# Mixers of a two-layer decoder trunk: second key choice in pieces around the stick sums, high parts behind the exponentials, branch order pooling, stick, attention

**Trace summary.** The page is one execution under the profiler, slowest core; times in us unless marked ns, Lnnn a source line. Parts: engine busy times, 40 slices in busy tenths (PEclk is TensorE's granted clock), DMA queues, the critical chain, the costliest instruction groups (busy, mean ns, idle before and its releaser), DMA issues.

```text
span 1330.5 us, 17989 instructions
## 1 busy us (share of the span) xinstructions
PE 1153.8 (87%) x6966; PEld 1029.7 (77%) x6967; DVE 813.3 (61%) x934; ACT 661.5 (50%) x715; POOL 254.4 (19%) x202
## 2 busy tenths in 40 slices
PE   2689887969898898599898966999979999999996
PEld 2679786858886798499797855889958787887885
DVE  5693727454665657630722554674546979779796
ACT  2425455233332314433565153564537777877774
POOL 0568436220000000187644120000000000000000
PEclk9979889989899998689998975999989999999998
DMA  9796345164577667454323150875648989889892
GB/s 338 233 354 222 129 176 205 61 222 164 204 280 286 219 230 278 137 169 149 127 97 110 64 189 2 284 270 166 199 134 315 343 294 330 317 305 340 298 329 83
DMA packets 142173, 287.87 MB, mean 216 GB/s; under 512 B 9988, under 2 KB 69532, under 8 KB 141852
## 3 DMA queue, kind: packets, MB, share of 16 engines
q1 hardware_dynamic: 138716, 285.60, 61.5%
q0 software_dynamic: 304, 1.05, 0.3%
q10 hardware_dynamic: 3088, 0.28, 0.2%
HBM read 285.86 MB, written 1.05 MB: 216 GB/s over the span
## 4 chain that ended last, share of the span: by engine, by line
PE 61%; DVE 15%; DMA 14%; ACT 5%; issue 4%; SPq 1%; POOL 0%; DVEq 0%; ACTq 0%
PE ps L746 59%; DMA ring<-in_w_gate_moe 4%; DMA ring<-in_w_gate_dense 3%; DMA ring<-in_w_in 3%; DVE acc L1586 2%; DVE wl L579 1%; DMA ring<-in_w_ada 1%; ACT wh L1273 1%; DMA ring<-in_w_down_dense 1%; DVE xn L1642 1%; DVE top L1641 1%; ACT whx L1273 1%; DVE xn L1637 1%; DVE x L1722 1%; DVE big L1715 1%
## 5 line engine op out<-in xcount | busy, mean ns | idle before, releaser
L1273 ACT ACTIVATE wh<-ring 128x2048 fp32r<-128x2048 f32 (+2 forms) x138 | 252.0, 1833 | 230.4 <-DMA ring<-in_w_in 67.2
L579 POOL TENSOR_TENSOR wl<-ring,wh 128x512 fp32r<-128x512 f32 (+1 forms) x192 | 248.5, 1326 | 519.1 <-ACT wh L1273 488.4
L746 PE MATMUL ps<-hTh,wl 128*128 128x256 f32 x976 | 277.9, 285 | 0.0
L579 DVE TENSOR_TENSOR wl<-ring,whx 128x2048 fp32r<-128x2048 f32 (+2 forms) x90 | 181.9, 2048 | 95.1 <-ACT whx L1273 95.1
L579 DVE TENSOR_TENSOR wl<-ring,wh 128x2048 fp32r<-128x2048 f32 (+1 forms) x90 | 193.0, 2168 | 65.3 <-ACT wh L1273 65.0
L746 PE MATMUL ps<-hTh,wh 128*128 128x256 f32 x760 | 218.7, 288 | 2.5 <-DVE hTl L1566 1.7
L746 PE MATMUL ps<-hTl,wh 128*128 128x256 f32 x760 | 215.2, 283 | 0.0
L1273 ACT ACTIVATE whx<-ring 128x2048 fp32r<-128x2048 f32 (+2 forms) x90 | 154.1, 1722 | 105.5 <-DMA ring<-in_w_gate_dense 59.0
L746 PEld LDWEIGHTS ps<-hTh,wl 128*128 128x128 f32 x976 | 191.3, 196 | 0.0
L746 PEld LDWEIGHTS ps<-hTh,wh 128*128 128x128 f32 x760 | 148.1, 195 | 6.8 <-issue 5.9
L746 PEld LDWEIGHTS ps<-hTl,wh 128*128 128x128 f32 x760 | 147.5, 194 | 0.1
(11 more groups left out here) (243 smaller groups left out, 2054.1 us busy)
## 6 DMA issues: line engine op xcount, KB each, us to landing
ring<-in_w_ada SPq DMA_DIRECT2D x48, 1024.0 KB, 6.6
ring<-in_w_down_moe SPq DMA_DIRECT2D x40, 1024.0 KB, 4.9
ring<-in_w_in SPq DMA_DIRECT2D x38, 1024.0 KB, 5.3
ring<-in_w_gate_moe SPq DMA_DIRECT2D x32, 1024.0 KB, 7.6
ring<-in_w_up_moe SPq DMA_DIRECT2D x32, 1024.0 KB, 6.0
ring<-in_w_gate_moe SPq DMA_DIRECT2D x16, 768.0 KB, 4.4
ring<-in_w_up_moe SPq DMA_DIRECT2D x16, 768.0 KB, 4.4
ring<-in_w_down_dense SPq DMA_DIRECT2D x10, 1024.0 KB, 7.4
```

The lines of the kernel that those rows point to most:

```text
L579: last = eng.tensor_tensor(low_of(key)[:, c], ring[:, slot(key), c], high_of(key)[:, c].bitcast(F32), ALU.subtract)
L746: return pe.matmul(o, a, b, start=start, stop=stop, **kw)
L1273: act.activation(high_of(key), ring[:, slot(key), 0:width(key)], ACT.Copy).then_inc(high, 1)
```

**Starting point.**

- median of 3 runs: 1328.78 us (1326.69 to 1329.27)
- profiled execution: 1332.32 us, span 1330.5 us
- granted TensorE clock, mean: 0.925 of full speed
- PE busy: 1153.8 us (87%)
- DVE busy: 813.3 us (61%)
- ACT busy: 661.5 us (50%)
- POOL busy: 254.4 us (19%)
- chain that ended last: PE 61%, DVE 15%, DMA 14%, ACT 5%, issue 4%
- mixer of layer 0, middle to end: about 95 to 300 us of the span
- mixer of layer 1, middle to end: about 590 to 795 us of the span

**Computes.**

```python
def hybrid_mixer(h, ...):
    proj = h @ w_in            # q_a, lat, k_rope, q_idx, k_idx, w_idx, u_pool, q_c, k_c, v_c, gates
    ...
    y_a = dsa_attention(q_a, k_a, v_a, q_idx, k_idx, w_idx).reshape(b, l, A_WIDTH)   # 384 wide
    y_b = multiscale_pool(u_pool, w_pool, pool_scale)                                # 256 wide
    y_c = stick_breaking_attention(...).reshape(b, l, C_WIDTH)                       # 256 wide
    g_a, g_b, g_c = jnp.split(jax.nn.sigmoid(gates), N_BRANCHES, axis=-1)
    merged = g_a * (y_a @ w_br_a) + g_b * (y_b @ w_br_b) + g_c * (y_c @ w_br_c)
    return merged @ w_out

# in dsa_attention, for each block of 128 queries:
    score = jnp.einsum('bqh,bqhk->bqk', w, jax.nn.relu(s))
    score = jnp.where(causal[None], score, -jnp.inf)
    _, idx = lax.top_k(score, k_sel)                  # k_sel = 64

# in stick_breaking_attention:
    log_keep = jnp.where(mask, jax.nn.log_sigmoid(-z), 0.0)
    within = jnp.einsum('bhqnj,js->bhqns', blk, later)
    a = jnp.where(mask, jnp.exp(jax.nn.log_sigmoid(z) + after), 0.0)

# each layer:
    y = hybrid_mixer(h, ...)
    x = x + gt1 * rmsnorm(y, norm_gains[layer, 1])
    h = rmsnorm(x, norm_gains[layer, 2]) * (1.0 + sc2) + sh2
    y = swiglu(h, ...) if layer % 2 == 0 else moe_swiglu(h, ...)
    x = x + gt2 * rmsnorm(y, norm_gains[layer, 3])
```

**Patch.** The order of work on the engines changes in four places; the arithmetic and the operations stay. VectorE takes the scores of the second tile, then the positive part of stick head 0, three rounds of the choice, the stick's softplus, and then the other five rounds and the mask; in layer 0 a modulation sum goes ahead of the second tile's scores. ScalarE takes the high part of a weight tile behind the stick's exponentials in slots 11 to 18. TensorE does the branch products in the order pooling, stick, attention, with the weighing of the second tile's values between the first two, in other PSUM banks; the loads of the branch weights follow that order, and the gates are added in it. Last, half 1 of the first gate tile of the channel part is split, on ScalarE and VectorE, after the residual and the norm and no longer ahead of them.

```diff
--- before.py
+++ after.py
@@ -191,6 +191,8 @@
     LOWER_PER = {w: sum(w in lower_by((kind, "moe", ch, h)) for kind, ch, h in ORDER) for w in LOWERS}
 
     SOFTMAX = (15, 17)
+    BRANCH_BANKS = [(0, 2, 3, 1), (5, 6, 7, 4), (0, 2, 3, 1)]
+    BRANCHES = (1, 2, 0)
 
     JOBS = []
     def job(bank, *key):
@@ -243,14 +245,16 @@
                 for kt in range(2):
                     for half in range(2):
                         job(4 + 2 * kt + half, "pT", l, 1, kt, half)
-        job(2, "av", l, 1)
-        for i in range(3):
+        for m in range(4):
+            job(BRANCH_BANKS[0][m], "br", l, 0, m)
+        job(4, "av", l, 1)
+        for i in (1, 2):
             for m in range(4):
-                job(4 + m if i != 1 else m, "br", l, i, m)
+                job(BRANCH_BANKS[i][m], "br", l, i, m)
         for b in range(4):
-            job(b, "y", l, b)
+            job(4 + b, "y", l, b)
         for j in range(4):
-            job(4 + j, "hT", l, j)
+            job(j, "hT", l, j)
         if l == 1:
             job(2, "route", l)
             job(2, "count", l)
@@ -424,7 +428,7 @@
         low = {w: sem("weights_low_parts_by_" + w) for w in ("vector", "gpsimd")}
         hT_high = sem("h_high_parts")
         hT_low = sem("h_low_parts")
-        br_used = sem("first_branch_weights_used")
+        br_used = sem("first_rows_of_attention_branch_used")
         merged_raw = sem("merged_unsplit")
         merged_high = sem("merged_high_parts")
         merged = sem("merged")
@@ -522,10 +526,10 @@
                 eng.wait_ge(acc_done, sums_to(l, j, key[3]))
             elif kind == "in":
                 wait_full(eng, "in", l, j)
-            elif kind == "br" and j == 0:
+            elif kind == "br" and j == 2:
                 eng.wait_ge(br_used, l + 1)
             elif kind == "br":
-                wait_full(eng, "br", l, j - 1, 3)
+                wait_full(eng, "br", l, min(j, 2), 3)
             elif kind == "out" and j < 3:
                 eng.wait_ge(out_used, 3 * l + j + 1)
             elif kind == "out":
@@ -656,7 +660,7 @@
                 elif kind == "in":
                     d = columns(s, w_in[l], *W_IN_SLOTS[j])
                 elif kind == "br":
-                    m, r0, k = [(w_br_a, 0, 2), (w_br_a, 2 * P, 1), (w_br_b, 0, 2), (w_br_c, 0, 2)][j]
+                    m, r0, k = [(w_br_b, 0, 2), (w_br_c, 0, 2), (w_br_a, 0, 2), (w_br_a, 2 * P, 1)][j]
                     d = rows(s, m[l], r0, k)
                 elif kind == "out":
                     d = rows(s, w_out[l], 2 * P * j, 2)
@@ -1149,17 +1153,18 @@
                         logits(l, 1)
                     if j == SOFTMAX[1] + 2:
                         turn_probabilities(l, 1)
-                weigh_values(l, 1)
-
-
-                for t in range(TT):
-                    wait_read(pe, "av", l, t)
-                wait_read(pe, "yb", l)
-                wait_read(pe, "yc", l, 1)
-                branches = [[(("br", l, 0), 2, 0, yaT[:, 0, :]), (("br", l, 0), 2, 1, yaT[:, 1, :]), (("br", l, 1), 1, 0, yaT[:, 2, :])],
-                            [(("br", l, 2), 2, k, ybT[:, k, :]) for k in range(2)],
-                            [(("br", l, 3), 2, k, ycT[:, k, :]) for k in range(2)]]
+                branches = [[(("br", l, 0), 2, k, ybT[:, k, :]) for k in range(2)],
+                            [(("br", l, 1), 2, k, ycT[:, k, :]) for k in range(2)],
+                            [(("br", l, 2), 2, 0, yaT[:, 0, :]), (("br", l, 2), 2, 1, yaT[:, 1, :]), (("br", l, 3), 1, 0, yaT[:, 2, :])]]
                 for i, parts in enumerate(branches):
+                    if i == 0:
+                        wait_read(pe, "yb", l)
+                    if i == 1:
+                        weigh_values(l, 1)
+                        wait_read(pe, "yc", l, 1)
+                    if i == 2:
+                        for t in range(TT):
+                            wait_read(pe, "av", l, t)
                     for n_part, (key, n, k, y) in enumerate(parts):
                         first, final = n_part == 0, n_part == len(parts) - 1
                         wait_loaded(pe, key)
@@ -1172,7 +1177,7 @@
                                           first and half == 0, final and half == 1, skip_group_check=True)
                             if final:
                                 last.then_inc(full_of("br", l, i, m), 1)
-                        if key[2] == 0 and k == 1:
+                        if key[2] == 2 and k == 1:
                             last.then_inc(br_used, 1)
 
                 for b in range(4):
@@ -1184,10 +1189,10 @@
                     for b in range(4):
                         t, half = b // 2, b % 2
                         for k in range(2):
-                            last = mm3(ps[:, b, :], tokens(2 * j + k, slice(t * P, (t + 1) * P)),
+                            last = mm3(ps[:, 4 + b, :], tokens(2 * j + k, slice(t * P, (t + 1) * P)),
                                        [x[:, k, half * 512:(half + 1) * 512] for x in w], j == 0 and k == 0, j == 3 and k == 1)
                         if j == 3:
-                            last.then_inc(full[b], 1)
+                            last.then_inc(full[4 + b], 1)
                     if j < 3:
                         last.then_inc(out_used, 1)
 
@@ -1400,7 +1405,7 @@
                         copy_out(key, vc[:, :, :], pairs(b))
                     else:
                         copy_out(key, gT[:, 2 * (j - 8):2 * (j - 8) + 2, :], pairs(b))
-                    if j < NIN - 1:
+                    if j < 11:
                         high_after(key)
                     if j == 7:
                         act.wait_ge(small_loaded, SMALL + 16)
@@ -1444,6 +1449,8 @@
                         act.wait_ge(stick_abs, HC * l + h + 1)
                         link(act.activation(s, s, ACT.Exp, scale=-1.0))
                         act.activation(s, s, ACT.Ln, bias=1.0).then_inc(stick_log, 1)
+                    if 11 <= j < NIN - 1:
+                        high_after(key)
 
                     for t in range(TT):
                         if j == SOFTMAX[0] + 2 and t == 0:
@@ -1465,18 +1472,19 @@
                 for m in range(4):
                     act.wait_ge(merged_raw, 4 * l + m + 1)
                     act.activation(hTh[:, 2 * m:2 * m + 2, :].rearrange("p a t -> p (a t)"), mraw[:, m % 2, :], ACT.Copy).then_inc(merged_high, 1)
-                for j in range(3):
+                for j in range(2):
                     high_after(("out", l, j))
 
                 for t in range(TT):
                     wait_full(act, "y", l, 2 * t)
                     wait_full(act, "y", l, 2 * t + 1)
-                    squares(5 * l + 2, t, ps[:, 2 * t:2 * t + 2, :].rearrange("p a b -> p (a b)"), xn[:, t, :])
+                    squares(5 * l + 2, t, ps[:, 4 + 2 * t:6 + 2 * t, :].rearrange("p a b -> p (a b)"), xn[:, t, :])
                     root(5 * l + 2, t)
                 for t in range(TT):
                     act.wait_ge(x_added, TT * 2 * l + t + 1)
                     squares(5 * l + 3, t, x[:, t, :], xn[:, t, :])
                     root(5 * l + 3, t)
+                high_after(("out", l, 2))
                 act.wait_ge(mod_ready, 2 * l + 2)
                 modulate("hT", l, 1)
                 high_after(("out", l, 3))
@@ -1623,10 +1631,10 @@
             def heads_view(c0, n, w=HEAD):
                 return natP[:, :, c0:c0 + n * w].rearrange("p t (h c) -> p t h c", h=n)
 
-            def choose(l, t):
+            def choose_scores(l, t):
 
                 nk = P * (t + 1)
-                s, tk = score[:, t, 0:nk], take[:, t, 0:nk]
+                s = score[:, t, 0:nk]
                 for i, h in enumerate((0, 1, 2, 3)):
                     wait_read(dve, "idx", l, t, h % 2)
                     r = relu_at(t, h % 2)[:, (h // 2) * nk:(h // 2 + 1) * nk]
@@ -1637,20 +1645,33 @@
                         link(dve.scalar_tensor_tensor(out=s, in0=r, scalar=w, in1=s, op0=ALU.mult, op1=ALU.add))
                 diag = score[:, t, nk - P:nk]
                 link(dve.tensor_tensor(diag, diag, const("not_causal"), ALU.add))
-                for _ in range(TOPK // 8):
+
+            def choose_best(l, t, times):
+
+                s = score[:, t, 0:P * (t + 1)]
+                for _ in range(times):
                     link(dve.max(top8[:, :], s))
                     link(dve.match_replace(s, top8[:, :], s, TAKEN))
+
+            def choose_mask(l, t):
+
+                nk = P * (t + 1)
+                s, tk = score[:, t, 0:nk], take[:, t, 0:nk]
                 link(dve.tensor_scalar(tk, s, TAKEN, None, ALU.is_equal))
                 diag = take[:, t, nk - P:nk]
                 link(dve.tensor_tensor(diag, diag, const("causal"), ALU.mult))
                 link(dve.tensor_scalar(tk, tk, -FAR, FAR, ALU.mult, ALU.add))
 
-            def stick(l, h):
+            def stick_positive(l, h):
 
                 dve.wait_ge(stick_abs, HC * l + h + 1)
```

(50 more changed lines are left out.)

**Outcome.** Change in run time: -2.9%.

| | before | after |
|---|---|---|
| median | 1329.03 us (1326.69 to 1334.77, 4 runs) | 1292.55 us (1291.35 to 1294.74, 4 runs) |
| profiled execution | 1332.32 us, span 1330.5 | 1292.73 us, span 1290.9 |
| granted TensorE clock, mean | 0.925 | 0.94 |
| PE busy | 1153.8 us | 1133.0 us |

The kernel became faster by 36.5 us; the ratio is 0.9706, 95% interval 0.9676 to 0.9735. TensorE has the same number of instructions (6966), and yet its busy time fell by 20.8 us: products that were there before ran faster.

What follows compares the result with a forecast made beforehand. TensorE was taken to bound both mixers, except where it stands still for a helper. Terms of 11.7 + 13.3 + 1.8 = 26.8 us saved gave a predicted 1302 us, range 1294 to 1312.

Steps and rivals of the forecast that it cites:

- The middle of the mixers: Mid-mixer, TensorE's three waits for VectorE's stick sums all go: 4.7 + 2.8 us in layer 0, 4.2 in layer 1, 11.7 us.
- The ends: End of each mixer: pooling first fills stops of 4.3 and 4.5 us and saves 2.2 and 2.3 us of low clock, 13.3 us.
- The residual: Gate split moved behind residual and norm: variance no longer held, ScalarE table load leaves about 1 us per layer, 1.8 us.
- The forecast's wait of 2.8 us: Layer 0, mid-mixer: TensorE's wait while ScalarE's exponentials stand behind a high part still loading goes, 2.8 us.
- The way to the other side: Deferred high parts reach GpSimd's low parts late; some eight projections per layer wait 2 us each, leaving 1333 us; given little chance.

**Why the prediction was wrong in its size.**

**What the change won, and by what.** The kernel went from 1329.03 to 1292.55 us. The main cause is that most of TensorE's stops inside the two mixers are gone, and with them most of the slow clock behind them. Cut at the same instructions, the traces give 19.1 us in the middles of the mixers (the input projection with the key choice and the stick heads), 14.7 us at their ends (the branch products) and 1.1 us around the residual. In the middles and ends together TensorE's idle time fell by 19.7 us, and its busy time for the same products by 14.1 us. That the clock is a cause of its own was shown by a kernel that kept the old order of all helpers, but let TensorE do 90 useless products in three of its stops: it took 1316.22 us against 1327.62, 11.4 us less for more work.

**The middle of the mixers, 11.7 us forecast, 19.1 us found: the failed step.** The forecast took off the three waits for the stick sums by their idle time alone, 4.7 + 2.8 + 4.2 us, and put the slow clock behind them at nothing, though for the ends it had counted that clock as well. In the kernel before the granted clock was 0.71, 0.50 and 0.66 in the three stretches of 3 us behind the 4.2 us wait of layer 1, and 0.78 and 0.63 in the stretches of layer 0 that hold its stops. Here are the two middles whole, from slot 10 to slot 17, first before, then after (length; busy time of PE, PEld, DVE, ACT, POOL; granted clock, DMA share, GB/s):

```profile
130.30:211.00 80.70, 68.70 (x469) 62.62 (x468) 44.95 (x90) 41.50 (x59) 36.20 (x28) 0.87 0.46 157
638.05:704.34 66.29, 61.31 (x453) 56.05 (x452) 28.07 (x78) 41.07 (x59) 35.46 (x29) 0.95 0.34 112
```

```profile
128.43:197.56 69.13, 62.50 (x469) 57.37 (x468) 50.36 (x93) 41.22 (x60) 39.13 (x28) 0.95 0.53 183
617.71:676.51 58.80, 57.90 (x453) 52.89 (x452) 28.97 (x78) 41.22 (x59) 35.44 (x29) 1.00 0.38 126
```

Layer 1 gained 7.5 us: its busy time fell by 3.4 us for the same 453 products, and the rest is the wait. Layer 0 gained 11.6 us: 6.2 us are faster products (the same 469), and 5.4 us idle time, as TensorE's waits fell from 11.3 us (7.5 for the stick sums, 2.8 for the first tile's softmax, 1.0 for ScalarE's copy) to 5.9 us. Together that is 9.5 us of idle time and 9.6 us of clock, where the forecast had 11.7 and none. The whole miss of the time is 9.5 us (1302 forecast, 1292.55 measured).

The 9.6 us are the figure of one pair of executions. In an execution of the changed kernel with only the gate split put back, whose middle of layer 0 has the same code and almost the same waits (5.7 us), the products of that middle took 3.5 us longer at a clock of 0.88. So some 6 to 10 us for the clock is as close as the traces come; no trace has it near nothing.

**Not all three waits went.** In layer 0 a wait of 3.3 us is left, at head 1, which the forecast did not see. VectorE now has the two halves of a stick head apart, and in layer 0 modulation sums stand between them; the chain of waits of the kernel after shows it:

```profile
151.61 0.57 DVE multi L1669
...
152.20 1.30 DVE acc L1594
...
153.52 2.17 DVE acc L1594
155.69 1.54 DVE pT L1676
```

The positive part (`multi`) was done at 152.18, the softplus (`pT`) only at 157.23, with the sums (`acc`) of 3.5 us in between. ScalarE's exponentials of that head had been ready at 151.02, and TensorE stood from 153.98 to 157.28, so by these times the wait should be gone without the sums there; that is an estimate, as no run left them out. Behind it the clock was low again, 0.83 and 0.60 in the next two stretches of 3 us. The forecast's wait of 2.8 us did go: ScalarE's exponentials no longer stand behind a load in flight.

**The ends, 13.3 us forecast, 14.7 us found: right.** The forecast had two stops, 4.3 us in layer 0 and 4.5 us in layer 1, and 2.2 and 2.3 us for the slow clock behind them. Pooling products now fill the time in which VectorE turns the probabilities in layer 0 (4.3 us) and ScalarE takes the sigmoid in layer 1 (4.5 us), and the clock of 0.50 and 0.59 behind those stops is 1.00. TensorE's busy time for these products fell by 2.2 and 2.3 us, just the forecast's terms; what was found beyond them is idle time, of which two further waits of 0.6 and 0.7 us for ScalarE's copies are the most. With the branch order alone in the kernel before, the ends gave back 7.1 and 7.5 us and the kernel took 1315.75 us against 1327.62.

**The residual, 1.8 us forecast, 1.1 us found: smaller than forecast, its whole worth open.** The forecast gave about 1 us in each layer to splitting the second half of the gate tile after the residual. In the trace before, that split held the variance back after the squares were in (by 1.3 us in layer 1), but ScalarE's table load of 1.28 us, ahead of the square root, covers nearly the same time; what the move sets free is VectorE's 1.4 us multiplication by the gain, which now runs beside that load. With this move alone undone the stretch from the squares to the transposed tiles took 0.8 us more in layer 1; in layer 0 it took no more, but there a slow clock had let the squares come late, behind the split, so that layer 0 says nothing of the move. The median of that kernel was 3.0 us above the changed kernel's (1295.54 us), and against the kernel before on its own chip it gained 29.4 us where the changed kernel gained 36.5. In its profiled execution 3.3 us more lie in the middle of layer 0, ahead of the move, where the clock was lower; how much of the medians' difference is the move's, no run shows.

**The way to the other side did not come.** The forecast's strongest way to a loss was that high parts taken later reach GpSimd's low parts too late. They did not: waits of TensorE on low parts are 2.2 us in layer 0 and 1.2 us in layer 1, against 1.5 and 1.1 before.

**The pieces of the middle need each other.** Alone, the choice in pieces around the stick sums gave 3.4 us and the high parts behind the exponentials 0.1 us; together they gave 10.3 us (1314.70 against 1324.96), and their trace has 17.4 us in the middles. With the choice in pieces alone, ScalarE in layer 0 stood at a high part whose load landed at 151.05, VectorE then did 4.2 us of modulation sums between the two halves of a head, and TensorE's stops moved to later heads, 4.7 and 6.1 us. With the high parts moved alone, VectorE was still in its choice, and GpSimd's low part, now beside the mask, made the mask 2.5 us longer: the wait for head 0 grew from 4.7 to 8.5 us in layer 0 and from 4.2 to 6.0 us in layer 1. The forecast had taken the waits as free terms of a sum; that did little harm only because the change makes both moves.

**What stays open.** The middle (10.3 us) and the branches (11.9 us) run alone give 22.2 us of the 36.5. In its own trace each of the two kernels lost 2.7 or 2.9 us in the part that it left as before, behind stops that are gone in the full change; the residual is 1 us or more; the rest, up to 8 us, is about as much as single executions of the same code differ (the middle's kernel alone from 1305.91 to 1318.32 us, the expert part by 7.5 us between profiled executions) and was not assigned.

**On the clock.** The trace before shows the granted clock of TensorE at 0.50 for a stretch of 3 us behind 4 us without work (layer 1), and at 1.00 again some 9 us after the work resumed. The Trainium skill, page "TensorE: Matmul & The Clock Gate", section "What's actually happening", has an idle array at half the pulses, 1.2 GHz, and a busy one at 2.4 GHz; the rows at 0.50 and 1.00 agree. By that rule, filling a stop with any work should keep the clock, and the kernel with useless products agrees, with 1.00 in all stretches of both middles.

**What to carry to other kernels.**

Price a stop of the bounding TensorE by its idle time and by the granted clock of the stretch behind it, in every stage and not only where the clock happened to be looked at: in the middles here the second part was about as large as the first. It is an estimate good to some us: with the same code and waits it moved by 3.5 us between executions. When two in-order helpers feed the same product, moving one of them alone may only hand the wait to the other; follow the chain of waits past the first release before adding the terms. When a step is cut in two, look at what then stands between the halves. Where the wait can't be removed, put ready work into it.

**What the runs showed of the hardware.**

- Useless work made the kernel faster: 90 products of 128x256 in stops of TensorE brought 11.4 us (1316.22 against 1327.62).
- The clock behind a stop of much the same length differs: behind 24 passes at 0.50 in layer 0 it was 1.00 in the kernel before, and 0.60 for another 5.5 us in the kernel with only the middle changed.
- With the same code, 469 products and waits of 5.7 and 5.9 us in the same stretch, TensorE was busy 66.0 us at a granted clock of 0.88 in one execution and 62.5 us at 0.95 in another.
- A mask multiplication of 128x128 on VectorE took 0.29 us with GpSimd idle and 1.23 us beside GpSimd's subtraction (four instructions, 5.08 us together); the three instructions of the mask took 3.4 us instead of 0.9. The Trainium skill, page "SBUF — State Buffer", section "SBUF: two separate sides", says that the port pair these two share is held by one of them for a whole instruction while the other is blocked; the four times longer multiplication fits that.
